# A two-head chunk scan with its mask added by TensorE, and the first norm moved into the activations of the first stage

### What is the reference?

```python
h = rmsnorm(x, norm1_w)             # x * rsqrt(mean(x*x)) * norm1_w
proj = h @ w_in                     # norm1_w can be put on x or on w_in's rows

def ssd_scan(x, dt, A, Bh, Ch):     # once forward, once backward; heads H = 8, P = 64, N = 128
    xdt = x * dt[..., None]
    a_cs = jnp.cumsum(dt * A, axis=-1)
    seg = a_cs[..., :, None] - a_cs[..., None, :]
    Lmat = jnp.exp(jnp.where(tril, seg, -jnp.inf))
    cb = jnp.einsum('bclhn,bcshn->bhcls', Cc, Bc)
    y_diag = jnp.einsum('bhcls,bcshp->bclhp', cb * Lmat, xdt)
    ...
    y_off = jnp.einsum('bclhn,bchpn,bhcl->bclhp', Cc, prev, jnp.exp(a_cs))
```

### What does the change do?

In the first stage norm1 no longer multiplies the weights: ScalarE's cast of the activations takes it as a scale, and VectorE's subtraction becomes one fused operation with the gain (`low`). Activations are handled one k tile at a time. The high parts of the key/value tokens move from VectorE to ScalarE and their low parts from GpSimd to VectorE; their sums of squares are taken later.

In the scan, two heads of one direction go together, and their products alternate between the two halves of TensorE's output rows. The low part of the decays stands in the same operand as the high part, so one matmul spreads them. VectorE's `args` is gone: a matmul of the identity with a triangle of -2^100 is added in PSUM (`forbid`), and ScalarE takes three exponentials of one chunk each in place of one. The split of w_out moves from GpSimd to VectorE, and the attention projection starts at step 1 of 8, its last tile behind all scan work.

```diff
-        def gain_weights(eng, n):
...
-            eng.tensor_tensor(w, w, norm1[:, k].unsqueeze(2).broadcast_to([P, count, WCOLS // count]), ALU.mult) \
...
+        def low(eng, s, k):
+
+            return eng.scalar_tensor_tensor(LO[s][:, k], X[s][:, k], norm1[:, k:k + 1], HI[s][:, k].bitcast(F32), ALU.mult, ALU.subtract)
...
+                for k in range(part * OWN_K, (part + 1) * OWN_K):
+                    done = act.activation(own_hi[:, k], X[0][:, k], ACT.Copy, scale=norm1[:, k:k + 1])
+                done.then_inc(own_hi_done, 1)
+
+            def kv_high(s, part):
+                act.wait_ge(kv_loaded[s - 1], 16)
+                for k in range(part * KD // KV_PARTS, (part + 1) * KD // KV_PARTS):
+                    done = act.activation(HI[s][:, k], X[s][:, k], ACT.Copy, scale=norm1[:, k:k + 1])
+                done.then_inc(kv_hi_done, 1)
...
+            def kv_low(s, part):
+                dve.wait_ge(kv_hi_done, KV_PARTS * (s - 1) + part + 1)
+                for k in range(part * KD // KV_PARTS, (part + 1) * KD // KV_PARTS):
+                    done = low(dve, s, k)
+                done.then_inc(kv_lo_done, 1)
...
-            gain_weights(dve, 0)
+            own_low(0)
             w_low(0)
-            for part in range(OWN_PARTS // 2, OWN_PARTS):
-                own_low(dve, part)
-            gain_weights(dve, 1)
+            for part in range(1, OWN_PARTS):
+                own_low(part)
             reduce(0, 0)
             w_low(1)
...
-                if u == 1:
-                    reduce(1, 0)
-                if u == 2:
-                    reduce(1, 1)
-                    kv_high(2)
+                kv_low(1, u)
...
-            for n in (2, 3, 4):
-                gain_weights(pool, n)
...
+            for u in range(UNITS):
                 unit_low(u)
...
+            h, d = n // 4 * 2 + n % 2, n // 2 % 2
+            return h, d, d * HEADS + h
...
+            def exps_within(n):
+                _, d, col = pair(n)
+                act.wait_ge(forbidden, n + 1)
+                for sc in range(NCH):
+                    act.activation(m[0:CH, n % WEIGHTS, sc * CH:(sc + 1) * CH], ps[0:CH, SP[n % AHEAD], sc * CH:(sc + 1) * CH], ACT.Exp,
+                                   bias=neg_cs[0:CH, sc, col:col + 1]).then_inc(exped, 1)
...
-                for sc in range(NCH):
-                    dve.tensor_scalar(arg[0:CH, n % 2, sc], ps[0:CH, SP + n % AHEAD, sc * CH:(sc + 1) * CH],
-                                      neg_cs[0:CH, sc, col:col + 1], 0.0, ALU.add, ALU.min).then_inc(arg_made, 1)
...
+                out = ps[:, SP[n % AHEAD], 0:OWN]
+                wait(pe, exped, NCH * (n - AHEAD + 1))
+                pe.matmul(out, minus[:, col:col + 1].broadcast_to([P, P]), cs[:], start=True, stop=True).then_inc(spread, 1)
+
+            def forbid(n):
+
+                _, d, _ = pair(n)
+                pe.wait_ge(grown_made, n + 1)
+                pe.wait_ge(spread_read, 2 * (n + 1))
+                pe.matmul(ps[0:CH, SP[n % AHEAD], 0:OWN].rearrange("p (c t) -> p c t", t=CH), unit[0:CH, 0:CH],
+                          tri[0:CH, d].unsqueeze(1).broadcast_to([CH, NCH, CH]), start=False, stop=True, skip_group_check=True) \
+                  .then_inc(forbidden, 1)
+
+            def weigh(p):
+
+                heads = [(*pair(n)[:2], n) for n in (2 * p, 2 * p + 1)]
+                pe.wait_ge(c_grown_made, 2 * (p + 1))
+                for h, d, n in heads:
+                    out = ps[h % 2 * HEAD:(h % 2 + 1) * HEAD, Y + h // 2 % 2]
+                    pe.matmul(out[:, 0:OWN], state[:, d, h * HEAD:(h + 1) * HEAD], c_grown[:, n % GROWN], start=d == 0, stop=False,
+                              skip_group_check=True)
+                pe.wait_ge(m_made, 2 * (p + 1))
+                for k, (at, sc, first, end) in enumerate(parts(p % 2)):
+                    for h, d, n in heads:
+                        out = ps[h % 2 * HEAD:(h % 2 + 1) * HEAD, Y + h // 2 % 2]
+                        last = pe.matmul(out[:, first:end], xdt[0:CH, d, sc, h * HEAD:(h + 1) * HEAD],
+                                         m[0:CH, n % WEIGHTS, at:at + end - first], start=False, stop=d == 1 and k == len(parts(d)) - 1,
+                                         skip_group_check=True)
                 last.then_inc(y_done, 1)
...
+            for p in range(STEPS):
+                if p == PER_TILE // 2:
                     pe.wait_ge(xdt_done, 2 * NCH * GROUPS)
...
+                if 2 * p + AHEAD < PAIRS:
+                    spread_cs(2 * p + AHEAD)
+                for n in (2 * p + 2, 2 * p + 3):
+                    if n < PAIRS:
+                        forbid(n)
+                if 2 * p + AHEAD + 1 < PAIRS:
+                    spread_cs(2 * p + AHEAD + 1)
+                if p < NCH:
+                    products(1, p)
+                if p >= OUT_FROM:
+                    project_attention(p - OUT_FROM)
+                wait(pe, skipped, p // 2 - 1)
+                weigh(p)
+                if p in (4, 6):
+                    add_squares(p // 2 - 2)
             for j in range((PAIRS - 1 - LATE) // PER_TILE, TILES):
                 add_squares(j)
+            project_attention(KD - 1)
```

More of the change, by code:

```diff
@@ L164, in project_phase @@
         w_loaded = [sem(f"w_loaded{i}") for i in range(SLOTS)]
-        w_gained = [sem(f"w_gained{i}") for i in range(STEPS)]
         w_hi_done = sem("w_hi_done")
@@ L300, in own_high @@
                 act.wait_ge(own_loaded[part], 16)
-                act.copy(own_hi[:, k_own[part]], X[0][:, k_own[part]]).then_inc(own_hi_done, 1)
+                if part == 0:
+                    act.wait_ge(norm_loaded, 16)
+                for k in range(part * OWN_K, (part + 1) * OWN_K):
[6 more added lines that the diff above has]
+                done.then_inc(kv_hi_done, 1)
             def w_high(n):
-                act.wait_ge(w_gained[n], 1)
+                act.wait_ge(w_loaded[n % SLOTS], 16 * (n // SLOTS + 1))
                 if n >= SLOTS:
@@ L347, in _ @@
                     unit_high(u - 1)
-                if u == 1:
-                    square(1, 1)
-                if u == 3:
-                    square(2, 0)
+                kv_high(1, u)
             unit_rstd(QS - 1)
             unit_high(QS - 1)
+            kv_high(2, 0)
+            w_high(8)
+            kv_high(2, 1)
+            w_high(9)
+            kv_high(2, 2)
+            kv_high(2, 3)
+            square(1, 0)
+            w_high(10)
+            square(1, 1)
+            square(2, 0)
+            make_rstd(1)
             square(2, 1)
[L355 to L358, removed]
             act.preload_act_table(ACT.Silu)
@@ L388, in reduce, with own_low @@
                    .then_inc(ssum_done, 1)
-            def kv_high(s):
-                dve.wait_ge(kv_loaded[s - 1], 16)
-                dve.tensor_copy(HI[s], X[s]).then_inc(kv_hi_done, 1)
+            def own_low(part):
+                dve.wait_ge(own_hi_done, part + 1)
+                for k in range(part * OWN_K, (part + 1) * OWN_K):
+                    done = low(dve, 0, k)
+                done.then_inc(own_lo_done[part], 1)
+            def kv_low(s, part):
[3 more added lines that the diff above has]
+                done.then_inc(kv_lo_done, 1)
             def w_low(n):
@@ L434, in _ @@
                     dve.wait_ge(q_gain_made, 1)
-                if u == 0:
-                    kv_high(1)
                 if u > 0:
                     normalise(u - 1)
-                if u == 1:
-                    reduce(1, 0)
-                if u == 2:
-                    reduce(1, 1)
-                    kv_high(2)
+                kv_low(1, u)
             scale_z(0)
             normalise(QS - 1)
-            reduce(2, 0)
+            kv_low(2, 0)
             scale_z(1)
             w_low(8)
-            reduce(2, 1)
+            kv_low(2, 1)
             scale_z(2)
             w_low(9)
+            kv_low(2, 2)
             scale_z(3)
+            kv_low(2, 3)
+            reduce(1, 0)
             w_low(10)
+            reduce(1, 1)
+            reduce(2, 0)
+            scale_unit(QS)
+            reduce(2, 1)
             for u in range(QS, UNITS):
-                scale_unit(u)
+                if u > QS:
+                    scale_unit(u)
                 if (u - QS) % 2:
@@ L470, in _ @@
         def _(pool):
[L471 to L474, removed]
             def unit_low(u):
@@ L479, in unit_low @@
                 pool.tensor_tensor(lo, un[:, u % 3, 0:n], hi.bitcast(F32), ALU.subtract).then_inc(ulo_done, 1)
-            for part in range(OWN_PARTS // 2):
-                own_low(pool, part)
-            pool.wait_ge(norm_loaded, 16)
-            for n in (2, 3, 4):
-                gain_weights(pool, n)
[L486 to L491, removed]
-                unit_low(u)
[L493 to L500, removed]
+            for u in range(UNITS):
+                unit_low(u)
         @block.tensor
@@ L546, in v_step @@
```

(163 more changed lines are left out.)

20 lines of the change are left out of this document (4 added, 16 removed).

### What did one profiled run look like?

The page is one execution under the profiler, slowest core; times in us unless marked ns, Lnnn a source line. Parts: engine busy times, 40 slices in busy tenths (PEclk is TensorE's granted clock), DMA queues, the critical chain, the costliest instruction groups (busy, mean ns, idle before and its releaser), DMA issues. The chain is left out here.

```text
span 814.5 us, 11207 instructions; the slowest of 8 cores (790.5 to 814.5 us)
## 1 busy us (share of the span) xinstructions
PE 736.0 (90%) x4325; PEld 672.5 (83%) x4325; DVE 452.1 (56%) x790; ACT 342.1 (42%) x543; POOL 240.8 (30%) x191
## 2 busy tenths in 40 slices
PE   2967999798899899999995899799999999998986
PEld 2857987665688899999994677499999999998986
DVE  6766330256478667685877665575554554523131
ACT  4345440357552735454434434555434334322120
POOL 3495240023462755482340544200101101100000
PEclk9989999869988788888998599999999999999989
DMA  8712200164172021000000710044444444424542
GB/s 250 225 52 78 85 21 0 43 206 161 28 249 96 2 70 69 2 1 1 1 2 11 235 53 1 4 151 155 154 131 132 154 131 135 136 57 130 129 119 63
DMA packets 27228, 75.79 MB, mean 93 GB/s; under 512 B 4002, under 2 KB 10374, under 8 KB 26536
## 3 DMA queue, kind: packets, MB, share of 16 engines
q1 hardware_dynamic: 27176, 75.08, 30.3%
HBM read 73.66 MB, written 1.40 MB: 92 GB/s over the span
## 5 line engine op out<-in xcount | busy, mean ns | idle before, releaser
L2123 DVE TENSOR_TENSOR first_w_lo<-first_w_raw,first_w_hi 128x1024 fp32r<-128x1024 f32 (+1 forms) x52 | 61.9, 1194 | 98.7 <-ACT first_w_hi L2076 98.7
L1223 DVE SCALAR_TENSOR_TENSOR conv<-r_ps,r_conv_w,conv 128x342 f32<-128x342 f32 x152 | 86.6, 572 | 7.3 <-ACT conv L1122 3.2
L85 PE MATMUL f_ps<-f_x_hi,first_w_hi 128*128 128x342 f32 x264 | 84.7, 321 | 0.0
L86 PE MATMUL f_ps<-f_x_lo,first_w_hi 128*128 128x342 f32 x264 | 84.5, 320 | 0.0
L87 PE MATMUL f_ps<-f_x_hi,first_w_lo 128*128 128x342 f32 x264 | 83.9, 318 | 0.0
L2076 ACT CAST first_w_hi<-first_w_raw 128x1024 fp32r<-128x1024 f32 (+1 forms) x52 | 52.9, 1019 | 64.3 <-DMA first_w_raw<-w_down_dram 41.0
L2191 POOL TENSOR_TENSOR f_hid_lo<-mix,f_hid_hi 128x342 fp32r<-128x342 f32 x22 | 20.3, 924 | 173.4 <-ACT f_hid_hi L2091 173.4
L85 PE MATMUL f_ps<-f_hid_hi,first_w_hi 128*128 128x342 f32 x132 | 44.6, 338 | 7.3 <-DVE first_w_lo L2123 7.3
L86 PEld LDWEIGHTS f_ps<-f_x_lo,first_w_hi 128*128 128x128 f32 x264 | 50.0, 189 | 0.1
L87 PEld LDWEIGHTS f_ps<-f_x_hi,first_w_lo 128*128 128x128 f32 x264 | 49.8, 189 | 0.0
L85 PEld LDWEIGHTS f_ps<-f_x_hi,first_w_hi 128*128 128x128 f32 x264 | 49.5, 188 | 0.1
(11 more groups left out here) (319 smaller groups left out, 2257.1 us busy)
## 6 DMA issues: line engine op xcount, KB each, us to landing
first_w_raw<-w_up_dram SPq DMA_DIRECT2D x33, 512.0 KB, 4.1
first_w_raw<-w_pre_dram SPq DMA_DIRECT2D x16, 512.0 KB, 3.8
first_w_raw<-w_down_dram SPq DMA_DIRECT2D x12, 512.0 KB, 6.7
l_w_raw<-w_up_dram SPq DMA_DIRECT2D x11, 512.0 KB, 4.2
a_bias<-bias_dram SPq DMA_DIRECT2D x20, 262.7 KB
r_x_odd<-x_ring_dram SPq DMA_DIRECT2D x3, 1384.0 KB, 6.5
first_w_raw<-w_ssm_dram SPq DMA_DIRECT2D x8, 512.0 KB, 8.0
first_w_raw<-w_out_dram SPq DMA_DIRECT2D x6, 512.0 KB, 5.8
```

What stands on the lines that cost most here:

```text
L85: pe.matmul(out, w_hi, x_hi, start=first, stop=False, skip_group_check=shared)
L86: pe.matmul(out, w_hi, x_lo, start=False, stop=False, skip_group_check=shared)
L1223: dve.scalar_tensor_tensor(conv[:, j], conv_bank(i, j)[:, k:k + OWN], conv_w[:, j, k:k + 1], conv[:, j], ALU.mult, ALU.add).then_inc(tap_s ...
L2123: dve.tensor_tensor(w_lo[r][:, c], w_raw[r][:, c], w_hi[r][:, c].bitcast(F32), ALU.subtract).then_inc(w_lo_done, 1)
```

### How fast was the old version?

| | |
|---|---|
| time, median of 3 runs | 811.74 us (811.28 to 812.24) |
| the profiled execution's own time | 816.26 us |
| its span on the slowest core, core 3 | 814.5 us |
| spans of all cores | 790.5 to 814.5 us |
| PE busy | 736.0 us, 90% |
| PEld (weight load) busy | 672.5 us, 83% |
| DVE (VectorE) busy | 452.1 us, 56% |
| ACT (ScalarE) busy | 342.1 us, 42% |
| POOL (GpSimd) busy | 240.8 us, 30% |

### What did the forecast say?

The prediction took TensorE as the scan loop's limit and TensorE's waits as the first stage's recoverable cost. It summed 811.7 - 12 (scan) - 7 (first stage) = 793 us, range 784 to 802 us.

### Faster or slower?

New time over old: 0.9749, so faster.

The changed kernel took 791.33 us, the kernel before 811.51 us in the same measurement; the ratio is 0.9749 (95% interval 0.9708 to 0.9791), so 17 to 24 us faster.

A forecast was written before the change was run, and what follows sets the result against it.

The forecast's parts named there:

- its two terms: Gains subtracted from 811.7 us: about 12 us in the scan and about 7 us in the first stage.
- That TensorE itself, not VectorE, was the limit of the old scan loop: Scan loop: PE busy all 40 us of two stretches, VectorE 24 us, ScalarE 17 us, so TensorE's own work counts.
- Two heads' products priced at 2.1 us in place of 3.8 us: Scan steps: alternating output halves overlaps two heads' passes, as in attention; about 13 us over 8 steps.
- The scan gains about 12 us: Scan: about 13 us from overlap, 1 us at low clock, 1 us from a moved projection tile, less 2 to 3 us.
- The way to the first product, forecast at 2 to 3 us of loss: Scan: first step needs exponentials of two pairs and ScalarE issues more of them, about 2 to 3 us lost.
- The mask matmul costs what the dropped low-part spread gives back: Scan, TensorE: the new mask matmul and the dropped low-part spread were to cancel out.
- Taking the limit off VectorE gains nothing by itself: Scan loop: removing VectorE's limit operations was to gain nothing by itself, since TensorE is the limit.
- The first stage gives about 7 us: First stage: of 16.2 us of TensorE waits behind the first load, about 7 us back through a shorter weight chain.
- The wait for sums, which the later sums of squares were to end: First stage: taking the sums of squares later was to end a 4.2 us wait of TensorE.
- The feared way to the other side: ScalarE's exponentials and the mask round trip pace the scan, key/value splits delay weight tiles: about 815 us; slower given 0.04.
- 793 us in all: Whole kernel: 811.7 - 12 - 7 = 793 us, range 784 to 802 us; faster given 0.94.

### Why the time was right and one of its two terms was not

The main cause of the gain is shown: TensorE runs the fp32 products of two heads, 64 output rows each, at the same time when their passes alternate between the two halves of its output rows. The six products of one head took 1.89 us before; those of two heads take 1.89 us now. Over 16 pairs and 8 steps that is 30.2 us against 15.1 us; with the first ones, at a lower clock, the traces have 31.9 us against 16.7 us. When the same passes were issued head by head, a step's products took 3.11 us and the scan loop went from 38.8 back to 47.4 us (58.7 us before the change). That run takes back 8.6 us and not 15 us, since neighbouring heads overlap at the seam even so; the rest of the 15 us is read from the two traces. The Trainium skill, "TensorEngine Tiling (Array Packing)", section Key Properties, says that tiles are independent and can run matmuls in parallel; by this trace that holds for fp32 products with 64 output rows, and the gain is the full factor of two that its Theoretical Speedup allows.

Point by point:

- That TensorE itself, not VectorE, was the limit of the old scan loop: right. PE was busy for all 40 us that were looked at, and in the whole loop it waited 0.1 us.
- Two heads' products priced at 2.1 us in place of 3.8 us, from attention's alternating passes: right, a little cautious. Measured 1.89 us.
- The scan gains about 12 us: right in sum. From the phase's first matmul to the last product it went from 71.5 to 60.3 us, 11.2 us, and the end behind it, up to SwiGLU's first product, became 1.2 us shorter (25.2 to 24.0 us, with a projection tile moved into it). Its parts were larger than forecast on both sides. The loop gained 19.9 us: 15 us by the overlap, and the rest as work left it: a projection tile (2.4 us), spreads (1.5 us, net of the masks), the second group's transposes (1.1 us) and part of its products of B and C (0.8 us), as means of the cores, less 0.7 us of new waits. The way to the first product, forecast at 2 to 3 us of loss, was mis-sized: it lost 8.8 us (12.6 to 21.4 us). As a mean of the cores, 4.8 us of that are matmuls that now come ahead of it, at a granted clock of 0.50 (masks 1.9 us, transposes 1.2 us, products of B and C 1.0 us, spreads 0.6 us), and 4.1 us are waits: 2.4 us for the low part of the decays, 1.7 us for ScalarE's exponentials of two pairs.
- The mask matmul costs what the dropped low-part spread gives back: nearly right. Spreads and masks take 9.6 us in the phase, where the spreads took 8.6 us.
- Taking the limit off VectorE gains nothing by itself: right for the sum, for a reason that was not foreseen. With the limit kept on VectorE and the mask's matmul left out, the ratio to the kernel before was 0.979 (0.974 to 0.984), beside 0.975 (0.971 to 0.979) for the whole change. But in the faster loop VectorE is near its limit: three small operations per pair added to it, whose results nobody reads, cost 6.8 us of loop. The mask saves about 5.4 us in the loop and loses 5.0 us ahead of it.
- The first stage gives about 7 us, out of 16.2 us of TensorE's waits behind the first load: this step failed. The new first stage with the old scan took 809.21 us, a ratio of 1.000 (0.995 to 1.005), and its last matmul comes at 153 to 154 us in the median in either kernel. The waits for low weights did fall, from 6.0 to 1.9 us as a mean of the cores, as the shorter chain promised. But waits for ScalarE's norms rose from 4.3 to 8.5 us, and the sum of the waits stayed (14.8 and 14.5 us). ScalarE took over the gained casts of the key/value tokens; from 14 to 150 us it works 64.5 us on core 7, where it worked 55.8 us before. The wait was taken as a cost that could be removed alone, and it was not asked which engine was next in line. The wait for sums, which the later sums of squares were to end, came back later in the stage (4.5 us as a mean before, 3.5 us after). In front of the longest wait for a norm (2.60 us, core 7) the trace shows a key/value split: VectorE waits 1.62 us for ScalarE's high part and takes 1.21 us for the low part before it scales a unit whose product was done over 8 us earlier. That moving the splits would shorten the stage was not tried; that the later sums of squares hold it up was tried, and moving them back left its end at 154 to 156 us.
- The feared way to the other side, that ScalarE paces the scan and the key/value splits turn the first stage's gain into waits: the scan's half did not come, since TensorE is busy for 23.6 of 24 us in the new loop. The first stage's half did, though the splits delayed the norms and not the weight tiles, and the forecast gave it no part of its sum.
- 793 us in all, measured 791.33 us: within the range, in part by luck. The scan's stages gave 12.4 us of the 20 and the first stage nothing, so the missing 7 us came from no step of the forecast. The new scan phase with the old first stage had a ratio of 0.985 (0.976 to 0.994), and the whole change with its sums of squares moved back had 0.986 (0.977 to 0.996), in separate measurements; the whole change's own 0.975 (0.971 to 0.979) is lower, and the intervals just overlap. In the profile of before four cores were granted a mean clock of 0.911 to 0.920. Among the four at 0.942 or more the median span is 796.1 us, and the median of all cores after, at 0.940 to 0.957, is 785.4 us: 10.7 us, which the scan accounts for. The per-core clocks of the timed executions before are not on record, so some 8 us stay open. The time is that of the slowest core, and from SwiGLU's first product to the end, where the kernel is unchanged, the cores of all profiles take 256 to 277 us.

### What carries over to other kernels?

fp32 products with 64 output rows can be paired by alternating their passes between the two halves of the output rows; look first whether another stage already does so, and take its row as the price. When TensorE's work in a loop shrinks, ask how much of the shorter loop the next engines are busy, and how long the first step's inputs take: here VectorE and ScalarE came to 73% and 78%, and the longer start gave back 8.8 of 19.9 us. When a wait of TensorE is one link in a chain of several engines, its removal counts only once the sum of TensorE's waits has fallen, and not the one entry. And compare spans only between cores with the same granted clock: a page of a core at 0.911 made TensorE's saving look like 35 us, where it is about 17 us.

### What did the runs show of the hardware that was not expected?

- Two heads' fp32 passes overlap in full even when most are only 114 columns long: 24 passes in 1.89 us. Issued head by head, they still overlap at the seam (3.11 us, not 3.8 us).
- A VectorE operation on a 16x16 tile took 0.15 us where GpSimd was idle (six cores of the kernel before), but 2.13 to 2.27 us, twice in a row, on all cores of the change, and ended each time 0.02 to 0.03 us after a GpSimd operation of 3.1 or 2.3 us beside it. In the kernel before the same happened on cores 4 and 7, where it met a GpSimd operation (2.33 and 2.35 us), and with the limit kept on VectorE on five cores, but for the first of the two operations alone (2.16 to 2.30 us, then 0.17 us). The Trainium skill, "SBUF — State Buffer", section Who interferes with whom, says that VectorE and GpSimd share a port pair under an exclusive lock; this trace agrees: the small operations waited out most of one large one and all of the next. TensorE's wait for what came behind them was 2.40 us.
